# A hybrid-attention step on eight cores: the middle's transposes by DMA, the weights of the output loaded later, the sample's queries block-diagonal

### What is the reference?

```
q, k = rmsnorm(qa) , rmsnorm(ka)                # 4 heads, two 64-wide halves c, values 128 wide
s = q_c . k_c / 8 - slope*|dist|, chunk-causal  # prompt: own 2048 keys; sample: 4096 cached keys + own 64
oa = softmax(s_0) v - lam * softmax(s_1) v      # branch A
ob = chunkwise retention(qb, kb, vb)            # branch B, state kept over chunks
oa = rmsnorm(oa) * g * silu(za);  ob = rmsnorm(ob) * silu(zb)
m = sigmoid(ga) * (oa @ w_oa) + sigmoid(gb) * (ob @ w_ob)
y = x + m @ w_out
```

### What was edited?

The transposes of the middle are issued as DMA transposes from SyncE's queue: cached keys (`turn_keys`), retention keys (`rk`), gated outputs (`gated_a`, `gated_b`), which now go through row buffers first. The gain of branch A's norm, once applied when the turned output was copied out, is multiplied into the weights `Woa` by VectorE. The sample's queries are stored as a block-diagonal pair, 128 rows by 2 times 64 columns a head, so that one matmul gives both halves' scores. Buffers move: the row buffers and the mask table lie in the third weight area, the first halves of `Woa` and `Wob` go over the cache buffers and are loaded after the sample's last unit, and gate weights 1 to 3 with the second halves are loaded from the first output step on instead of after the last rz. The planner's cost tables follow.

```diff
+TURN_DMA_US = 1.5
+TURN_LANDS_US = 2.5
...
+        if kind == "rk":
+            made["turned_k", b] = on("sp", TURN_DMA_US, product) + TURN_LANDS_US
...
@@ -475,10 +465,10 @@
 
         score(0)
         for k, group in enumerate(groups):
-            for u2, j2 in groups[k + 2] if k + 2 < len(groups) else ():
-                if u2[0] == "s" and u2[1] < 8 and j2 == 0:
-                    for i in range(2):
-                        put(("ct", u2[1], i))
+            for ahead, what in ((3, "turn_keys"), (0, "load_keys")):
...
+    qT_s = sb("qT_s", [128, 4, 2, NS], BF)
...
-    Woa = [Wv[:, 0:4, :], Wrz[:, 0:4, :]]
-    Wob = [Wv[:, 4:8, :], Wrz[:, 4:8, :]]
-    Wout = [WA[:, i * 4096:(i + 1) * 4096].rearrange("p (k n) -> p k n", k=8) for i in range(2)]
+    Woa = [Wq[:, 0:4, :], Wrz[:, 0:4, :]]
+    Wob = [Wq[:, 4:8, :], Wrz[:, 4:8, :]]
+    Wout = [WA[:, (i + 1) * 4096:(i + 2) * 4096].rearrange("p (k n) -> p k n", k=8) for i in range(2)]
...
+    ar = Area(WA[:, 8192:12288])
+    rows_a = [ar.take(384) for _ in range(3)]
+    rows_b = [ar.take(512) for _ in range(2)]
+    Ttab = ar.take(512).rearrange("p (h c) -> p h c", h=4)
...
+        def own_q(h):
+
+            return qT_s[:, h, :, :].rearrange("p c q -> p (c q)")
...
                 need("kcT", u[1], j // 2)
                 need("qT", 0)
                 for h in range(4):
-                    for c in range(2):
-                        ins = e.matmul(two[c][:, h * 64:h * 64 + 64], lhsT=kcT[j // 2][64 * c:64 * c + 64, j % 2, h, :],
-                                       rhs=qT_s[64 * c:64 * c + 64, h, :], start=(h == 0), stop=(h == 3),
-                                       skip_group_check=True)
+                    ins = e.matmul(two[0][:, h * 128:(h + 1) * 128], lhsT=kcT[j // 2][:, j % 2, h, :], rhs=own_q(h),
+                                   start=(h == 0), stop=(h == 3), skip_group_check=True)
...
-        def ct(g, i, bk):
-            take(bk, "kcT", g, i)
-            need("kc", g)
-            for kb in range(2):
-                for h in range(4):
-                    n = kb * 4 + h
-                    ins = e.transpose(out=banks_bf[bk][:, n * 128:(n + 1) * 128],
-                                      in_=kc[:, 2 * i + kb, h * 128:(h + 1) * 128], identity=ident[:])
-            ins.then_inc(up("fill_mm", "ct", g, i), 1)
...
-        def rt(b, bk):
-            nt = blk_info(b)[1]
-            take(bk, "kbT", b)
-            need("khat", b)
-            for h in range(4):
-                ins = e.transpose(out=banks_bf[bk][:, h * 128:h * 128 + nt], in_=khat[0:nt, h * 128:(h + 1) * 128],
-                                  identity=ident[0:nt, 0:nt])
-            ins.then_inc(up("fill_mm", "rt_mm", b), 1)
...
-        def rb(b, n, bk):
-            take(bk, "obT", b)
-            need("gated_b", b + n - 1)
-            out_tr(bk, b, n, obT, gate_s[1]).then_inc(up("fill_mm", "rb_mm", b), 1)
-
-        def oa(b, n, bk):
-            take(bk, "oaT", b)
-            need("gated_a", "sf" if b == 0 else ("p", (b + 1) // 3, 3))
-            out_tr(bk, b, n, oaT, gate_s[0]).then_inc(up("fill_mm", "oa_mm", b), 1)
...
+                if i == 0:
+                    need("gsub_w", fb // 4)
                 for b in range(17):
                     if fb == 0 and blk_info(b)[0] < c0 + n and sum(blk_info(b)) > c0:
-                        need("oaT" if i == 0 else "obT", turned_with[("oa", "rb")[i], b])
+                        for key in turned_rows(b) if i == 0 else [("obT", b)]:
+                            need(*key)
                 for c in range(4):
...
-        def oa(b, n, bk):
-            c0, nt, own = rows_turned(b, n)
-            e.wait_ge(*at("oa_mm", b))
-            e.mul(out=oaT[:, :, c0:c0 + nt], in_=banks_bf[bk][:, 0:4 * own].rearrange("p (h t) -> p h t", h=4)[:, :, 0:nt],
-                  mul=gsub[:, 0:1]).then_inc(up("oaT", "oaT", b), 1)
...
             c0, nt = blk_info(b)
             e.wait_ge(*at("brs", b))
+            if b >= 3:
+                e.wait_ge(*at("obT", b - 2))
             for h in range(4):
                 gated = gate_s[1][0:nt, h * 128:(h + 1) * 128] if b == 0 else obT[:, h, c0:c0 + 128]
-                ins = e.scalar_tensor_tensor(out=gated, in0=och[h][0:nt, :], scalar=brs[0:nt, h:h + 1], in1=gated,
+                turned = rows_b[b % 2][:, h * 128:(h + 1) * 128] if b else gated
+                ins = e.scalar_tensor_tensor(out=turned, in0=och[h][0:nt, :], scalar=brs[0:nt, h:h + 1], in1=gated,
                                              op0=ALU.mult, op1=ALU.mult)
             ins.then_inc(up("b_norm", "gated_b", b), 1)
...
+        def norm_gain(i):
+            e.wait_ge(*at("w", "oab", 0, i))
+            e.tensor_scalar(out=Woa[i], in0=Woa[i], scalar1=gsub, scalar2=None, op0=ALU.mult
+                            ).then_inc(up("gsub_w", "gsub_w", i), 1)
+
+        def gate_in(fb, t, half):
+            if (fb, t) == gate_order[0]:
+                norm_gain(0)
+
         def gate(fb, t, half):
             n = OUT_TILES[t][1]
             i = state["gate"] % 2
             state["gate"] += 1
+            if state["gate"] == 5:
+                norm_gain(1)
...
+        def gated_a(u):
+            if u == "sf":
+                e.wait_ge(*at("s_out"))
+                e.wait_ge(*at("pv_mm", ("s", 7), 3))
+                for i in range(2):
+                    load(("w", "oab", i, 0), (Woa, Wob)[i][0], half_cols((w_oa, w_ob)[i], 0))
...
+        def load_keys(g):
+            if g < 7:
+                for i in range(2):
+                    e.wait_ge(*at("kcT", g, i))
+                load_cached_keys(g + 1)
...
-        def rz(b, bk):
-            if b == 16:
-                e.wait_ge(*at("rz_mm", 16))
-                load_gate(1)
-                load_gate(2)
-                load_gate(3)
-                for i in range(2):
-                    load(("w", "oab", i, 1), (Woa, Wob)[i][1], half_cols((w_oa, w_ob)[i], 1))
-
...
-                e.wait_ge(*at("gated_a", normed_order[-1]))
-                e.wait_ge(*at("obT", 15))
+                for u in gated_order[-3:]:
+                    e.wait_ge(*at("oaT", u))
+                for b in (15, 16):
+                    e.wait_ge(*at("obT", b))
+                load_gate(1)
+                for i in range(2):
+                    load(("w", "oab", i, 1), (Woa, Wob)[i][1], half_cols((w_oa, w_ob)[i], 1))
+                load_gate(2)
+                load_gate(3)
                 for i in range(2):
                     load(("w", "out", i), Wout[i], half_cols(w_out, i))
...
+        def turn_keys(g):
+
+            e.wait_ge(*at("kc", g))
+            for i in range(2):
+                if g:
+                    e.wait_ge(*at("s_mm", ("s", g - 1), 2 * i + 1))
+                e.dma_start_transpose(out=kcT[i].rearrange("p b h k -> p (b h) k"),
+                                      in_=kc[:, 2 * i:2 * i + 2, :].rearrange("p b c -> p (b c)")
+                                      ).then_inc(up("kcT%d" % i, "kcT", g, i, by=16), 16)
+
+        def rk(b, bk):
+            nt = blk_info(b)[1]
+            e.wait_ge(*at("khat", b))
+            if b:
+                e.wait_ge(*at("rs_mm", b - 1))
+            e.dma_start_transpose(out=kbT.rearrange("p (h t) -> p h t", h=4)[:, :, 0:nt], in_=khat[0:nt, :]
+                                  ).then_inc(up("kbT", "kbT", b, by=16), 16)
+
+        def gated_a(u):
+            e.wait_ge(*at("gated_a", u))
+            if u == "sf":
+                e.dma_start_transpose(out=oaT[:, :, 0:NS], in_=gate_s[0][0:NS, :]).then_inc(up("oaT_s", "oaT", u, by=16), 16)
+                return
+            n, c0 = len(TILES[u[1]]), blk_info(TILES[u[1]][0])[0]
+            e.dma_start_transpose(out=oaT[:, u[2], c0:c0 + 128 * n].rearrange("p (m t) -> p m t", m=n),
+                                  in_=rows_a[rows_slot[u]][:, 0:128 * n]
+                                  ).then_inc(up("oaT%d" % rows_slot[u], "oaT", u, by=16), 16)
+
+        def gated_b(b):
+            c0, nt = blk_info(b)
+            e.wait_ge(*at("gated_b", b))
+            e.dma_start_transpose(out=obT[:, :, c0:c0 + nt], in_=rows_b[b % 2] if b else gate_s[1][0:NS, :]
+                                  ).then_inc(up("obT%d" % (b % 2 if b else 2), "obT", b, by=16), 16)
```

More of the change, by code:

```diff
@@ L143 @@
 LATER_US = 1.0
-FLOAT_US = 2.0
+TURN_DMA_US = 1.5
+TURN_LANDS_US = 2.5
 class Plan:
@@ L287, in estimate @@
         elif kind in self.DVE_US:
-            product = on("dve", self.DVE_US[kind] + 0.27 * (wide - 1), product)
+            product = on("dve", self.DVE_US[kind], product)
         made["bank", bk] = product
         made[(kind, *args[:-1])] = product
-        if kind == "ru":
+        if kind == "rk":
+            made["turned_k", b] = on("sp", TURN_DMA_US, product) + TURN_LANDS_US
+        elif kind == "ru":
             made["state", b + 1] = on("pool", 0.65, product)
@@ L294, in estimate @@
             made["root_b", b] = on("pool", ROOT_US, on("dve", 1.0, product))
```

(104 more changed lines are left out.)

49 lines of the change are left out of this document (9 added, 40 removed).

### Where does the old version spend its time?

The page is one execution under the profiler, slowest core; times in us unless marked ns, Lnnn a source line. Parts: engine busy times, 40 slices in busy tenths (PEclk is TensorE's granted clock), DMA queues, the critical chain, the costliest instruction groups (busy, mean ns, idle before and its releaser), DMA issues.

```text
span 732.6 us, 17061 instructions; the slowest of 8 cores (724.7 to 732.6 us)
## 1 busy us (share of the span) xinstructions
PE 673.9 (92%) x5442; PEld 387.9 (53%) x5442; DVE 354.2 (48%) x985; ACT 377.1 (51%) x738; POOL 220.9 (30%) x585
## 2 busy tenths in 40 slices
PE   3969998889999998999999899998999999999997
PEld 1434554456565655656564565554444445666643
DVE  2575776425455554556646566564222233222243
ACT  3456665487677768766766766672332200333200
POOL 2054543613151421424232243344222201222210
PEclk9999999999999999999999999999999999999999
DMA  8947997596140404404040300019910069600024
GB/s 164 171 142 178 207 240 160 108 163 105 20 59 3 58 9 53 60 2 59 3 58 3 66 3 2 1 27 156 207 30 1 1 186 265 196 1 1 1 101 145
DMA packets 40777, 62.50 MB, mean 85 GB/s; under 512 B 19121, under 2 KB 21297, under 8 KB 39922
## 3 DMA queue, kind: packets, MB, share of 16 engines
q0 software_dynamic: 23136, 25.33, 25.1%
q1 hardware_dynamic: 17554, 36.08, 16.0%
HBM read 68.77 MB, written 17.83 MB: 118 GB/s over the span
## 4 chain that ended last, share of the span: by engine, by line
PE 70%; DVE 8%; ACT 7%; issue 7%; DMA 5%; POOL 2%; DVEq 0%; SPq 0%; ACTq 0%; POOLq 0%
PE psall L807 13%; PE psall L1068 8%; PE psall L1074 8%; PE psall L1089 8%; PE psall L1101 8%; PE psall L937 7%; PE psall L835 5%; PE psall L897 4%; PE psall L976 3%; ACT TMP L1204 3%; DMA v_p<-TMP 3%; DMA OAB<-x_p 2%; ACT KVQ L1139 1%; PE psall L879 1%; PE psall L962 1%
## 5 line engine op out<-in xcount | busy, mean ns | idle before, releaser
L1204 ACT ACTIVATE TMP<-psall,consts 128x768 bf16<-128x768 f32 (+2 forms) x204 | 159.7, 831 | 34.3 <-PE psall L879 19.0
L1604 DVE SCALAR_TENSOR_TENSOR TMP<-TMP,psall 128x512 f32<-128x512 f32 (+2 forms) x80 | 47.4, 594 | 115.7 <-PE psall L1089 57.0
L835 PE MATMUL psall<-WA,XNT 128*128 128x512 bf16 (+1 forms) x432 | 95.3, 385 | 5.2 <-DVE XNT L1342 4.4
L807 PE MATMUL psall<-WB,XNT 128*128 128x512 bf16 (+1 forms) x432 | 93.9, 367 | 4.3 <-ACT WA L1250 1.6
L1811 POOL TENSOR_TENSOR KVQ<-TMP 128x512 bf16<-128x512 f32 (+2 forms) x40 | 43.1, 1077 | 148.1 <-DVE TMP L1604 148.1
L937 PE MATMUL psall<-KVQ,TMP 128*128 128x129 bf16 x1088 | 84.8, 221 | 3.2 <-DVE TMP L1553 1.6
L1276 ACT ACTIVATE TMP<-psall,consts 128x512 f32<-128x512 f32 (+2 forms) x40 | 24.6, 615 | 105.2 <-PE psall L1068 75.6
L937 PEld LDWEIGHTS psall<-KVQ,TMP 128*128 128x128 bf16 x1088 | 65.4, 98 | 23.7 <-issue 19.1
L835 PEld LDWEIGHTS psall<-WA,XNT 128*128 128x128 bf16 (+1 forms) x432 | 40.2, 103 | 50.9 <-issue 12.8
L897 PE MATMUL psall<-KVQ 64*128 64x384 bf16 (+2 forms) x408 | 54.2, 310 | 8.4 <-ACT TMP L1204 6.2
L807 PEld LDWEIGHTS psall<-WB,XNT 128*128 128x128 bf16 (+1 forms) x432 | 37.6, 99 | 40.9 <-issue 6.3
(11 more groups left out here) (166 smaller groups left out, 1093.8 us busy)
## 6 DMA issues: line engine op xcount, KB each, us to landing
OAB<-x_p SPq DMA_DIRECT2D x15, 512.0 KB, 10.9
y_p<-KVQ SPq DMA_DIRECT2D x24, 256.0 KB, 2.2
KVQ<-x_p SPq DMA_DIRECT2D x9, 512.0 KB, 5.6
k_p<-TMP SPq DMA_DIRECT2D x16, 256.0 KB, 3.1
v_p<-TMP SPq DMA_DIRECT2D x16, 256.0 KB, 6.5
WB<-w_in POOLq DMA_DIRECT2D x16, 256.0 KB, 8.7
WA<-ck POOLq DMA_DIRECT2D x8, 512.0 KB, 6.0
WA<-cv POOLq DMA_DIRECT2D x8, 512.0 KB, 8.3
```

Source lines behind the costliest of these rows:

```text
L807: ins = e.matmul(dst, lhsT=XNT[:, kc_, c0:c0 + nt], rhs=Wt[:, kc_, cols], start=(kc_ == 0), stop=(kc_ == 7))
L835: ins = e.matmul(dst, lhsT=XNT[:, c, c0:c0 + nt], rhs=Wt[:, c, cols], start=(c == 0), stop=(c == 7))
L1204: ins = e.activation(out=p[:, 0:768].rearrange("p (c n) -> p c n", c=2)[:, :, c0:nq], in_=two[:, :, c0:nq], func=AF.Exp, bias=btab[:, col: ...
L1604: e.scalar_tensor_tensor(out=u[i][:, 0:n], in0=th[i][:, 0:n], scalar=1.0, in1=banks[4 * half + 2 + m][:, 0:n], op0=ALU.add, op1=ALU.mult). ...
```

### How fast was the old version?

| | before |
|---|---|
| time, median of 3 runs | 728.53 us (728.45 to 731.1) |
| profiled execution, its own time | 734.2 us |
| span of its slowest core | 732.6 us |
| TensorE busy | 673.9 us (92%) |
| ScalarE / VectorE / GpSimd busy | 377.1 / 354.2 / 220.9 us |
| chain that ended last, TensorE's share | 70% |
| granted clock of TensorE, mean | 0.993 to 1.0 |

### What did the forecast say?

TensorE was taken to set the pace in the middle, busy 93 to 94% between 190 and 400 us. Transposes, late tiles and awaited gate weights summed as 728.5 - 26 + 3 + 4 = 709.5 us; predicted 710, range 697 to 732.

### Did it help?

New time over old: 0.9936, so faster.

The changed kernel takes 725.14 us (median of 5 runs, 723.72 to 725.92), the kernel before 729.65 us in the runs beside it. The ratio is 0.9936, interval 0.9915 to 0.9957: 4.5 us or 0.6% faster, where 18.5 us were forecast. In the experiments, runs in which one die was disturbed are left out; of the one with the sample's half rows only two of four remain.

What follows compares the result with a forecast made beforehand.

Steps and rivals of the forecast that it cites:

- 26 us saved by taking 332 transposes off TensorE: In the middle, 332 transposes for cached keys, retention keys and gated outputs leave TensorE at 78 ns each, saving 26 us.
- 3 us for turned tiles that land late: In the middle, TensorE loses 3 us to transposed tiles that arrive late by DMA.
- 4 us for gate weights that are issued later: Gate weights issued later are awaited for 4 us; 256 KB pieces land in 8.7 us, eight to a group.
- same: The outcome that the kernel's time stays the same, chance 0.07, against faster 0.74 and slower 0.19.
- TensorE's busy share of 93 to 94%: Between 190 and 400 us TensorE sets the pace; whatever leaves it shortens the run unless a new wait comes.
- Estimated to land in about 4 us: A tile transposed by DMA lands in about 4 us, judged from 256 KB SyncE stores landing in 3.1 us.
- the latency was hidden as forecast: Projections and attention steps of several us between a retention key and its use mostly hide the DMA latency.
- The way to a slower run that the prediction feared most: Slow DMA transposes queue on SyncE; TensorE waits over 1 us more at each of 33 key tiles, ending near 745 us.
- The sample's scores: Nearly no gain: 256 small matmuls at about 30 ns, 7.7 us, cost as much as 128 double-width ones at about 60 ns.

### Why was the prediction right in its direction and wrong in its size?

The forecast was 710 us: 26 us saved by taking 332 transposes off TensorE, less 3 us for turned tiles that land late and 4 us for gate weights that are issued later. The time was 725.14 us, faster by 4.5 instead of 18.5 us. The direction held and the range of 697 to 732 us too; the size failed. A gain of 0.6% counts as the same time at a threshold of 2%, and "same" had been given a chance of 0.07.

**Main cause: the wait for the second gate weights, and the low clock behind it.** The 4 us booked for gate weights that are issued later were not worked out. The prediction took a group of gate weights for eight loads of 256 KB; it is one load of 1024 KB, and the trace of before has its row, with 17.5 us to landing:

```profile
WB<-w_in POOLq DMA_DIRECT2D x3, 1024.0 KB, 17.5
```

What was not followed is the way from the issue to the first use. Before, GpSimd asked for the weights 5.6 us ahead of the first gate matmul (slowest core):

```profile
489.73 1.69 POOL L1633 DMA_DIRECT2D WB<-w_in  x3 [0.91 <-PE psall L807]
```

```profile
495.33 1.89 PE L1068 MATMUL psall<-XNT,WA 128*128 128x512 bf16 x8
```

After the change it asks 12.8 us behind it, once the last turned tiles have landed; TensorE stands for 2.8 to 6.0 us, and where it stood longest it runs its next eight matmuls in 3.57 us instead of 1.89. With the gate steps reordered so that the first ten need no new weights, and nothing loaded earlier, this wait is gone and the kernel took 714.84 us: ratio 0.9794 against 0.9936, so 10.3 of the 15 us by which the time lay above the forecast came back, give or take some 3 us by the two intervals. Of these 7.0 are in the median core's time from the first gate matmul to the end (239.7 to 232.7 us): that much the wait and its clock cost there, where 4 were booked. The rest is in how far the slowest core lies above the median (7.4 us run by run in the changed kernel, 4.2 with the new order). It isn't shown to come from the weights: in the kernel before, the same distance was 1.7 us in one series of runs and 3.4 us in another. The new order of gate steps wasn't tried on the kernel before, where TensorE stood for no gate weights.

**The transposes were booked too dear.** The 26 us are 332 transposes at 78 ns each. That price came from busy times of groups, which hold the tail of a pipelined matmul that the next group overlaps. The timeline of before has four of them and the start of the next group 0.22 us later:

```profile
487.08 0.39 PE L1000 MATMUL psall<-ident,TMP 128*128 128x128 bf16 x4
487.30 1.89 PE L807 MATMUL psall<-WB,XNT 128*128 128x512 bf16 x8
```

That is 55 ns each, and sixteen put back took 0.90 us, 56 ns each: 332 take an estimated 18.6 us of TensorE's time and not 26, the term that is furthest off in us. By the Trainium skill ("TensorE: Matmul & The Clock Gate", section "Wait — 56ns, not 53.3ns?") matmuls of 128 columns start 55.6 ns apart at the full clock; both rows agree. Nor is that time always on the path. With 272 transposes put back ahead of the retention scores the middle grew by only 3.1 us, though they occupy TensorE for 15.2 us, because it stood there waiting for evictions. So the step failed that read TensorE's busy share of 93 to 94% as a promise that whatever leaves it shortens the run: a transpose's price depends on its place. In the other direction, a wait went with the transposes that wasn't counted: before, TensorE stood 1.7 us in the output stage until ScalarE had copied out turned rows.

**A loss that was not booked: the clock in the middle.** In the new order of steps two gate multiplications came to stand between an eviction and the end of an attention unit on VectorE. TensorE waited 1.3 and 1.9 us for the PSUM banks, and its granted clock, 1.00 throughout the middle before, fell at these two places on all cores (to 0.91 over 20 us on core 4). With the two steps moved behind the next retention update the kernel took 721.48 us, 3.1 us better by the ratios; both waits were gone, and the clock's loss in the middle went from 4.9 to 1.7 us.

**The turned tiles.** Estimated to land in about 4 us, with 3 us lost to them: they land in 2.4 to 3.2 us (the sample's two in 5.3), and TensorE's waits in the middle hold none for them. So the latency was hidden as forecast and the 3 us weren't lost there; but GpSimd stood 4.08 us for the last ones before it asked for the gate weights, so part of their price lies in the wait above. With the two gate multiplications moved, two of the eight cores did wait for a turned retention key, 0.5 and 1.3 us. By the Trainium skill ("Advanced Engine Details and Errata", section "X-Bar Transpose (TRN2)") transposing DMAs are as fast as regular ones; the trace nearly agrees while the queues are quiet, 3.2 us for the 256 KB tiles of cached keys against 2.7 us for the 256 KB key stores from the same engine (3.1 us in the kernel before). The way to a slower run that the prediction feared most, transposes that queue behind each other on SyncE, did not happen here. Something like it came once the weight loads were issued early again, as before the change: issuing one transpose took up to 12.71 us, TensorE waited 20.1 us and the kernel took 738.32 us. By the Trainium skill ("DMA: Bandwidth & Descriptors", section "Issuing engines are not separate DMA queues") transfers started by different engines run on the same 16 DMA engines and interleave. In that run the turned tiles landed 0.5 to 1.9 us behind the last of the five weight loads under way, which fits; which resource was full isn't shown.

**The sample's scores** were booked as nothing, since the prediction let twice the columns cost twice the 30 ns of a small matmul. With the queries and scores by 64-row halves again the middle is 1.7 us shorter, so the block-diagonal form seems to cost about that; the times don't resolve it.

Put together, on the median core, where the pieces add: with both the gate steps and the two multiplications reordered it takes 705.2 us, 20.5 us less than the kernel before on the same chip (725.7 us), where 23 were forecast for the transposes less the late tiles. That these are so near is partly luck, since the price, the place and the late tiles were each off. Of the 20.5 us the changed kernel loses 7 to the late weights and about 4 to the order in the middle, which leaves about the 9.0 us that its median core gains. In the time, set by the slowest core, the two don't add: the reorderings gave back 10.3 and 3.1 us alone, and 11.7 us together (ratio 0.9776 against 0.9936, 714.28 us). How far the slowest core lies above the median grew from 1.7 to 7.4 us and is the rest of the missing gain; in the traced runs that core is one that began attention late (147.8 us against 141.5), and why stays open.

### What carries over to other kernels?

Price work removed from TensorE from start to start in the timeline, at its place, and ask what else is waited for there. When loads are moved later, count from the issue to the first use: here weights asked for 12.8 us behind the first gate matmul cost 7 us on the median core, and doing the work that needs no new weights first gained it back without touching the loads. After a change, look at the granted clock stage by stage and at all cores: short waits that were not there before can cost twice, once as a wait and once by the clock, and the slowest core can lose what the median gains.

### What did the hardware show unexpectedly?

- Waits of 1.3 and 1.9 us, with smaller ones near them, were enough in the middle for the granted clock to fall, on all eight cores, at the same two steps. The length of a wait doesn't settle it: behind waits of 1.1 to 1.4 us near 253, 353 and 401 us it didn't fall on any core, and with the 272 extra transposes the wait of 1.9 us stayed on all eight while the clock fell there on three only. In the gate stage of the changed kernel it fell behind waits of 5.0 us and more and not behind those of 2.8 and 3.6 us; with the sample by half rows it fell at one of 2.5 us and not at one of 3.3 us.
- DMA transposes that issue in 1.16 to 1.18 us on a quiet queue took 5.84 and 12.71 us beside weight loads, and one of them landed 27.9 us after issue, when the loads were done.
- Eight 64-row matmuls of 64 columns seem no dearer than four 128-row ones of 128 columns: the middle was 1.7 us shorter in the run with them, which also read the scores differently.
